# A fused mixer layer on eight cores: the second row block of the next tile is scaled and turned ahead of the output blocks

## The chip, the cores and the metric

The kernel runs on the 8 cores of one Trainium2 chip. Each core works on its own part of the batch with the same program and no traffic between cores. The time is device microseconds of the slowest core. A core has TensorE (matmuls), VectorE, ScalarE, GpSimd, and SyncE, whose program here only issues DMAs; all its DMAs stand in one queue, and GpSimd's in another.

## The reference

One decoder layer over x of shape (32, 2048, 1024):

```python
h = rmsnorm(x, g_pre)
proj = h @ w_in                      # 1024 -> 2048
val, gate = proj[..., :1024], proj[..., 1024:]
y_pool = pool_mixer(val[..., :384])  # causal window means 2, 4, 8, 16, then a map
y_ssm = s5_mixer(val[..., 384:768])  # diagonal complex state space, gelu, GLU
y_att = memory_attention(val[..., 768:], mem)   # 4 heads into 256 memory tokens
y = concatenate([y_pool, y_ssm, y_att]) * silu(gate)
x = x + rmsnorm(y @ w_out, g_post)
```

## The kernel before

A core has 4 sequences of 2048 positions, cut into 8 tiles of 1024 positions, tile 0 to tile 7. A tile is 8 row blocks of 128 positions. A row block of the input, called a front, goes through these stages: SyncE loads it (`load_front`, L372, tile `xn`), ScalarE squares and sums it (`square`, L517, tile `junk`), GpSimd raises the sum to the power -0.5 (`front_rstd`, L1311), VectorE scales it to bf16 (`h_scale`, L883, tile `hb`), and SyncE turns it with a transposing DMA into the tile of turned rows (`turn_x`, L403). There are three `xn` buffers and two `hb` buffers, so a load waits for the scaling of the front three before it, and a scaling for the turn of the front two before it.

Turned rows of tile n lie in slot n % 2: slot 0 is `slot_a`, slot 1 is part of `late`. The same slot later takes the output blocks of that tile, at buffer j % 4 for block j (buffer 3 is in `late` in both cases). This ties the front of tile n+1 to the output of tile n-1, as both use one slot.

Step n (1 to 7) of the program does the projections, the state space part and the attention of tile n, mixed with the 8 output blocks of tile n-1, and then the gates of tile n. An output block j of tile n-1 goes through: 16 matmuls on TensorE (`out_half`, L1636), square and two small operations on ScalarE (`out_square`, `out_rstd`, L575 to L584), a scaled copy on VectorE (`out_norm`, L989, here "norm j"), a DMA on GpSimd's queue that adds the rows of x to it (`residual`, L1324, "residual j"), and the store on SyncE's queue (`store`, L383, "store j"). Norm j for j of 4 and more waits until store j-4 has landed:

```python
if j >= 4:
    e.wait_ge(out_st[k].sem, out_st[k].at(n, j - 4))
```

TensorE's matmuls of output block j wait for norm j-2, whose bank in PSUM they take over, and the first two gate chunks of tile n (`gate_chunk`, whose matmuls are at L1442) for norms 6 and 7.

The order of everything is written out by hand in each engine's program. F is the list of fronts of tile n+1 in the order 6, 7, 0, 1, 2, 3, 4, 5, so F0 is row block 6, F1 is row block 7, F2 is row block 0 and so on. `advance(f)` on SyncE is the turn of f and then the load of the front three after it, so `advance` of F1 loads F4. The turn of F2 waits for the landing of store 4, since it writes where that block lay. Step 7 has no next tile, so F is empty there. In steps 2, 4 and 6 a new sequence begins, and the keys and values of its memory are computed as well.

Of the kernel before, what the change touches and what calls it, by code (L numbers as in the profile page):

```python
# [59 lines left out]
def build_nc(NB, L):  # L60
# [24 lines left out]
    with contextlib.ExitStack() as es:  # L85
# [126 lines left out]
        def order(n):  # L212
            return (6, 7, 0, 1, 2, 3, 4, 5) if n else tuple(range(8))

        def of_tile(n):
            f = [("x", n, j) for j in order(n)]
            return f if tiles[n][1] else f + [("m", tiles[n][0], j) for j in range(2)]
# [49 lines left out]
        def by_pe(front):  # L267
            return front[1] == 0

        def xk(q):  # L270
            return q if q < 8 else q % 3
# [61 lines left out]
        def rows(d, n, j):  # L333
            b, i = tiles[n]
            return d[b, i * T:(i + 1) * T, :].rearrange("(m j) d -> j m d", j=Q)[j]
# [21 lines left out]
        def mem_area(b):  # L357
            return Area((late[:, 10256:11280] if b == 0 else SB.base[:, 0:1024]).bitcast(BF16))

        def sync_program(e):  # L360
# [3 lines left out]
            def load_front(front):  # L364
                q = fpos[front]
                kind, n, j = front
                if q >= 11:
                    e.wait_ge(fr_h.sem, fr_h.at(*fronts[q - 3]))
                elif q >= 8:
                    e.wait_ge(fr_h.sem, fr_h.at(*fronts[q % 3]))  # L370
                src = rows(x_d, n, j) if kind == "x" else mem_d[n, j * 128:(j + 1) * 128, :]
                e.dma_start(out=xb[xk(q)].v([[1, 1024]]), in_=src).then_inc(x_ld[xk(q)].sem, 16)  # L372
# [4 lines left out]
            def store(n, j):  # L377
                k = j % 4
                if n + 1 < N:
                    e.wait_ge(x_add[k].sem, x_add[k].at(n, j))  # L380
                else:
                    e.wait_ge(o_x.sem, o_x.at(j))
                e.dma_start(out=rows(out_d, n, j), in_=ons[n % 2][k].v()).then_inc(out_st[k].sem, 16)  # L383

            def turn_x(front):
                q = fpos[front]
                kind, n, j = front
                e.wait_ge(fr_h.sem, fr_h.at(*front))
                if kind == "m":
                    e.wait_ge(pool_g.sem, pool_g.at(n * NT - 1, 2))  # L390
                    e.wait_ge(out_st[3].sem, out_st[3].at(n * NT - 2, 7))
                    e.dma_start_transpose(out=mem_area(n).v([[256, 8], [1, 128]], off=128 * j),
                                          in_=hb[q % 2].v([[128, 8], [1, 128]])).then_inc(x_t[q % 2].sem, 16)
                    return
                if n == 1 and j == 6:
                    e.wait_ge(kmm.sem, kmm.at(2))
                    e.wait_ge(k_cp.sem, k_cp.at(5))
                    e.wait_ge(w3_cp.sem, w3_cp.at(1))
                elif n > 1 and j < 6:
                    e.wait_ge(out_st[j // 2].sem, out_st[j // 2].at(n - 2, j // 2 + 4))  # L400
                elif n > 1:
                    e.wait_ge(gmm.sem, gmm.at(n - 2, 7))
                e.dma_start_transpose(out=hTs[n % 2].v([[128, 8], [1, 128]], off=1024 * j),  # L403
                                      in_=hb[q % 2].v([[128, 8], [1, 128]])).then_inc(x_t[q % 2].sem, 16)

            def turn_u(n, c):
                if c == 0:
                    e.wait_ge(um_cp.sem, um_cp.at(n, order(n)[7]))
                    e.wait_ge(glu_mm.sem, glu_mm.at(n - 1, 5))
                e.dma_start_transpose(out=Ug[c].v([[128, 8], [1, 128]]),  # L410
                                      in_=Um[n].v([[128, 8], [1, 128]], off=1024 * c)).then_inc(u_t[c].sem, 16)

            def load_next(front):
                if fpos[front] + 3 < len(fronts):
                    load_front(fronts[fpos[front] + 3])
# [36 lines left out]
            def advance(front):  # L452
                turn_x(front)
                load_next(front)
# [5 lines left out]
            for n in range(1, N):  # L460
                F = of_tile(n + 1) if n + 1 < N else []
                advance(of_tile(n)[7])
                for c in range(3):
                    turn_u(n, c)
                for f in of_tile(n)[8:]:
                    advance(f)
                for f in F[:1]:
                    advance(f)
                store(n - 1, 0)
                store(n - 1, 1)  # L470
                for f in F[1:2]:
                    advance(f)
                store(n - 1, 2)
                store(n - 1, 3)
                for f in F[2:3]:
                    load_next(f)
                store(n - 1, 4)
                store(n - 1, 5)
                for f in F[2:3]:
                    turn_x(f)  # L480
                store(n - 1, 6)
                for f in F[3:4]:
                    advance(f)
                store(n - 1, 7)
                for f in F[4:7]:
                    advance(f)
# [346 lines left out]
        def vector_program(e):  # L833
# [41 lines left out]
            def h_scale(front):  # L875
                q = fpos[front]
                o = 4 * (q % 3)
                if q >= 2 and by_pe(fronts[q - 2]):
                    e.wait_ge(fr_t.sem, fr_t.at(*fronts[q - 2]))
                elif q >= 2:  # L880
                    e.wait_ge(x_t[q % 2].sem, x_t[q % 2].at(*fronts[q - 2]))
                e.wait_ge(fr_r.sem, fr_r.at(*front))
                e.tensor_scalar(out=hb[q % 2].v(), in0=xb[xk(q)].v([[1, 1024]]), scalar1=st_in.v([[1, 1]], off=o + 1),  # L883
                                scalar2=32.0, op0=ALU.mult, op1=ALU.mult).then_inc(fr_h.sem, 1)

            def u_copy(n, j):
                e.wait_ge(umm.sem, umm.at(n, j))
                if n > 0 and j == order(n)[0]:
                    e.wait_ge(att_g.sem, att_g.at(n - 1, 1))
                e.tensor_copy(out=Um[n].v([[128, 24], [1, 16]], off=16 * j),  # L890
                              in_=pA.v([[16, 24], [1, 16]], off=512 * (j % 2))).then_inc(um_cp.sem, 1)

            def glu_mult(n, u):
                e.wait_ge(glu_t.sem, glu_t.at(n, u))
                if u > 1:
                    e.wait_ge(ssm_g.sem, ssm_g.at(n, u - 2))
                o = 0 if u % 2 else 1032
                e.scalar_tensor_tensor(out=TT.v([[1, 512]], off=o + 516), in0=TT.v([[1, 512]], off=o), scalar=1.0,  # L898
                                       in1=glu_bank(n, u).v([[1, 512]]), op0=ALU.add, op1=ALU.mult
                                       ).then_inc(glu_m.sem, 1)  # L900
# [263 lines left out]
            F = 12  # L1164
# [92 lines left out]
            for n in range(1, N):  # L1257
                F = of_tile(n + 1) if n + 1 < N else []
                now = of_tile(n)[6 if n == 1 else 7:]
                for p, j in enumerate(order(n)):  # L1260
                    if p < 6:
                        glu_mult(n - 1, p)
                    u_copy(n, j)
                    if p % 2 == 1 and p // 2 < len(now):
                        h_scale(now[p // 2])
                window_sum(n - 1, 2)
                pool_gate(n - 1, 2)
                state(n, 0)
                if tiles[n][1] == 0:
                    V_copy(tiles[n][0])  # L1270
                for f in F[:1]:
                    h_scale(f)
                out_norm(n - 1, 0)
                out_norm(n - 1, 1)
                att_scale(n, 0)
                carry_in(n, 1)
                rotate_in(n, 1, 0)
                out_norm(n - 1, 2)
                rotate_in(n, 1, 1)
                out_norm(n - 1, 3)  # L1280
                att_scale(n, 1)
                for f in F[1:2]:
                    h_scale(f)
                scans(n, 1)
                out_norm(n - 1, 4)
                rotate_out(n, 1, 0)
                out_norm(n - 1, 5)
                att_scale(n, 2)
                rotate_out(n, 1, 1)
                out_norm(n - 1, 6)  # L1290
                for f in F[2:3]:
                    h_scale(f)
                att_scale(n, 3)
                out_norm(n - 1, 7)
                gate_phase(n)
# [664 lines left out]
```

## Time and profile before

| | us |
|---|---|
| median of 3 runs | 953.08 |
| lowest and highest run | 950.39, 954.1 |
| profiled execution, its own time | 959.63 |
| its span on the slowest core, core 3 | 958.1 |
| TensorE busy on core 3 | 901.0 (94%) |
| VectorE busy | 680.7 (71%) |
| ScalarE busy | 625.8 (65%) |
| GpSimd busy | 183.4 (19%) |

The page and the trace are those of core 3. The spans of all cores run from 945.4 to 958.1 us. A row such as "A <- B" of the waits says that engine A stood idle until B was done. The number in brackets behind an instruction of a timeline is the idle time of its engine before it, with what ended it. The DMA share of a stretch is the mean busy share of the core's 16 DMA engines; it can come out a little over 1, since packets overlap.

### The profile page before, as it was taken

To read this page: it belongs to the slowest core of one execution; us is meant where nothing else is said; L and a number is where in the kernel's file an instruction comes from. 1 tells how busy PE (TensorE), PEld (TensorE's weight loads), DVE (VectorE), ACT (ScalarE), POOL (GpSimd) and SP (SyncE) were. 2 spreads that over 40 slices of the span, in tenths; PEclk is the share of its full clock that TensorE was granted. 3 is DMA by queue.
4 is the path that set the end of the run, shared out by engine and by line. 5 is a ranking of instruction groups with operands and counts; after the bars stand their busy time and mean duration, and the time that the engine had idled before them with its cause. 6 is when DMAs were issued, how large, how long until landed. Compare 5 with 4: busy or idle time off the path is not lost.

```text
span 958.1 us, 16671 instructions; the slowest of 8 cores (945.4 to 958.1 us)
## 1 busy us (share of the span) xinstructions
PE 901.0 (94%) x5520; PEld 441.8 (46%) x5520; DVE 680.7 (71%) x791; ACT 625.8 (65%) x911; POOL 183.4 (19%) x227
## 2 busy tenths in 40 slices
PE   1899888999999999998999999998999999999996
PEld 0575244544555445444555445443555444544542
DVE  4875758666975778666876768666877668667857
ACT  6677686368845786377755796377664787267754
POOL 1501402212131111212030111211041120301030
PEclk9998789999999999999999999999999999999999
DMA  8935607449745895368956897449845795229344
GB/s 244 245 76 180 109 14 185 100 107 218 192 114 118 175 226 150 67 124 189 206 108 114 167 239 154 67 101 194 205 117 100 154 245 140 45 42 216 95 176 177
DMA packets 124596, 141.24 MB, mean 147 GB/s; under 512 B 91808, under 2 KB 96608, under 8 KB 124512
## 3 DMA queue, kind: packets, MB, share of 16 engines
q1 hardware_dynamic: 113568, 107.01, 43.1%
q0 software_dynamic: 10800, 33.10, 20.1%
q8 instruction: 46, 0.75, 0.3%
q14 instruction: 38, 0.31, 0.1%
q10 hardware_dynamic: 144, 0.07, 0.0%
HBM read 88.57 MB, written 33.55 MB: 127 GB/s over the span
## 4 chain that ended last, share of the span: by engine, by line
PE 75%; DMA 13%; DVE 4%; issue 3%; ACT 3%; SPq 1%; POOL 1%; DVEq 0%; ACTq 0%; POOLq 0%
PE ps_all L1442 35%; PE ps_all L1636 15%; PE ps_all L1419 8%; PE ps_all L1435 7%; DMA out<-slot_a 4%; DMA wkv<-w_kv 2%; DMA out<-late 2%; PE ps_all L1576 2%; DMA xn<-x 2%; DMA slot_a<-x 1%; DMA late<-x 1%; PE ps_all L1504 1%; PE ps_all L1554 1%; PE ps_all L1480 1%; PE ps_all L1529 1%
## 5 line engine op out<-in xcount | busy, mean ns | idle before, releaser
L1636 PE MATMUL ps_all<-late,Gt 128*128 128x512 bf16 x1024 | 231.5, 380 | 0.2
L1442 PE MATMUL ps_all<-slot_a,wi 128*128 128x512 bf16 x832 | 190.8, 386 | 3.4 <-ACT wi L708 1.3
L1442 PE MATMUL ps_all<-late,wi 128*128 128x512 bf16 x832 | 185.9, 381 | 7.6 <-DVE slot_a L989 7.6
L1636 PEld LDWEIGHTS ps_all<-late,Gt 128*128 128x128 bf16 x1024 | 95.6, 98 | 124.7 <-issue 17.3
L1442 PEld LDWEIGHTS ps_all<-late,wi 128*128 128x128 bf16 x832 | 80.0, 98 | 103.0 <-issue 10.1
L1442 PEld LDWEIGHTS ps_all<-slot_a,wi 128*128 128x128 bf16 x832 | 80.5, 99 | 99.9 <-issue 10.9
L1311 POOL TENSOR_TENSOR st_in<-st_in,small 128x1 f32<-128x1 f32 x72 | 56.2, 780 | 278.4 <-ACT junk L517 278.3
L575 ACT ACTIVATE junk<-ps_all 128x1024 bf16<-128x1024 f32 x64 | 65.5, 1024 | 56.6 <-PE ps_all L1636 55.5
L989 DVE SCALAR_TENSOR_TENSOR late<-ps_all,st_out,gpost 128x1024 f32<-128x1024 f32 x40 | 51.3, 1282 | 47.0 <-ACT st_out L584 34.5
L517 ACT ACTIVATE junk<-xn 128x1025 bf16<-128x1025 f32 x67 | 70.7, 1056 | 15.2 <-DMA xn<-x 14.6
L1318 POOL TENSOR_TENSOR Gt<-late,Gt 128x512 bf16<-128x512 f32 x48 | 57.0, 1189 | 117.6 <-DVE late L898 117.5
L1435 PE MATMUL ps_all<-Ug,wg 128*128 128x512 bf16 x288 | 71.0, 384 | 2.4 <-ACT Ug L594 2.4
L632 ACT ACTIVATE Gt<-ps_all 128x1024 bf16<-128x1024 f32 x48 | 48.8, 1022 | 35.0 <-PE ps_all L1442 34.9
L898 DVE SCALAR_TENSOR_TENSOR late<-late,ps_all 128x512 f32<-128x512 f32 x48 | 32.9, 686 | 53.9 <-ACT late L531 48.5
L531 ACT ACTIVATE late<-ps_all 128x512 f32<-128x512 f32 x48 | 28.6, 595 | 54.5 <-PE ps_all L1435 54.3
L883 DVE TENSOR_SCALAR hb<-xn,st_in 128x1024 bf16<-128x1024 f32 x67 | 60.5, 904 | 5.0 <-POOL st_in L1311 4.9
L964 DVE TENSOR_TENSOR late<-late,csT 128x1032 f32<-128x1032 f32 x48 | 59.0, 1229 | 4.2 <-DVE late L942 2.6
L989 DVE SCALAR_TENSOR_TENSOR slot_a<-ps_all,st_out,gpost 128x1024 f32<-128x1024 f32 x24 | 30.8, 1283 | 43.5 <-ACT st_out L584 26.2
L556 ACT ACTIVATE PY<-ps_all 128x1024 bf16<-128x1024 f32 x60 | 60.5, 1009 | 1.1 <-PE ps_all L1554 1.0
L942 DVE TENSOR_TENSOR_SCAN late<-late 128x516 f32<-128x516 f32 x48 | 56.5, 1218 | 2.2 <-DVE late L935 2.2
L620 ACT ACTIVATE ld<-Up 96x1040 bf16<-96x1040 bf16 (+1 forms) x48 | 51.0, 1062 | 3.7 <-DVE PY L1006 2.7
L1324 POOL DMA_DIRECT2D late<-x x32 | 27.7, 866 | 127.9 <-DVE late L989 127.9
(155 smaller groups left out, 1267.9 us busy)
## 6 DMA issues: line engine op xcount, KB each, us to landing
xn<-x SPq DMA_DIRECT2D x59, 512.0 KB, 4.8
out<-late SPq DMA_DIRECT2D x40, 512.0 KB, 5.5
late<-x POOLq DMA_DIRECT2D x32, 512.0 KB, 8.1
slot_a<-x POOLq DMA_DIRECT2D x24, 512.0 KB, 7.7
out<-slot_a SPq DMA_DIRECT2D x24, 512.0 KB, 5.9
Gt<-w_in SPq DMA_DIRECT2D x9, 512.0 KB, 18.4
xn<-mem SPq DMA_DIRECT2D x8, 512.0 KB, 5.2
wi<-x SPq DMA_DIRECT2D x8, 512.0 KB, 9.9
```

The source lines that it names most:

```text
L517: e.activation(out=junk.v([[1, 1025]]), in_=xb[xk(q)].v(), func=AF.Square, accum_out=st_in.v([[1, 1]], off=4 * (q % 3))).then_inc(fr_sq.se ...
L556: e.activation(out=exp_rows(n, u).v([[1, 1024]], off=1024 * mc), in_=score_bank(n, mc).v(), func=AF.Exp).then_inc(pexp.sem, 1)
L575: e.activation(out=junk.v([[1, 1024]]), in_=out_bank(n, j).v(), func=AF.Square, accum_out=st_out.v([[1, 1]], off=4 * (j % 2))).then_inc(o_ ...
L883: e.tensor_scalar(out=hb[q % 2].v(), in0=xb[xk(q)].v([[1, 1024]]), scalar1=st_in.v([[1, 1]], off=o + 1), scalar2=32.0, op0=ALU.mult, op1=A ...
L942: e.tensor_tensor_scan(out=g.v(), data0=T3.v(), data1=g.v(), initial=0.0, op0=ALU.mult, op1=ALU.add).then_inc(scan.sem, 1)
L964: e.tensor_tensor(out=p2, in0=ir, in1=cs, op=ALU.mult).then_inc(rout.sem, 1)
L989: e.scalar_tensor_tensor(out=ons[n % 2][k].v(), in0=out_bank(n, j).v(), scalar=st_out.v([[1, 1]], off=o + 2), in1=gpost.v(), op0=ALU.mult, ...
L1318: e.tensor_tensor(out=gv, in0=TT.v([[1, 512]], off=516 if u % 2 else 1548), in1=gv, op=ALU.mult).then_inc(ssm_g.sem, 1)
L1419: ins = e.matmul(pA.v([[1, 384]], off=512 * (j % 2)), lhsT=hTs[n % 2].v([[1, 128]], off=j * 1024 + dc * 128), rhs=wi.v([[1, 384]], off=dc ...
L1435: ins = e.matmul(glu_bank(n, u).v([[1, 512]], off=512 * half), lhsT=wg.v([[1, 128]], off=ct * 768 + oc * 128), rhs=Ug[ct].v([[1, 512]], of ...
L1442: ins = e.matmul(bank.v([[1, 512]], off=512 * h), lhsT=wi.v([[1, 128]], off=dc * 2048 + col), rhs=hTs[n % 2].v([[1024, 4], [1, 128]], off= ...
L1636: ins = e.matmul(out_bank(n, j).v([[1, 512]], off=512 * h), lhsT=Gt.v([[1, 128]], off=c * 1024 + j * 128), rhs=wo.v([[1, 512]], off=c * 10 ...
```

## The change

On SyncE, `advance` of F1 moves ahead of store 0, so the turn of F1 and the load of F4 are issued right behind those of F0. The stores 0 to 5 then stand in a row. The load of F5, which stood ahead of store 4, and the turn of F2, which stood behind store 5, are now one `advance` behind store 5. On VectorE the scaling of F1 moves from behind norm 3 to behind the scaling of F0, ahead of norm 0. TensorE, ScalarE and GpSimd keep their order.

```diff
@@ sync_program, step n
-                for f in F[:1]:
+                for f in F[:2]:
                     advance(f)
-                store(n - 1, 0)
-                store(n - 1, 1)
-                for f in F[1:2]:
+                for j in range(6):
+                    store(n - 1, j)
+                for f in F[2:3]:
                     advance(f)
-                store(n - 1, 2)
-                store(n - 1, 3)
-                for f in F[2:3]:
-                    load_next(f)
-                store(n - 1, 4)
-                store(n - 1, 5)
-                for f in F[2:3]:
-                    turn_x(f)
                 store(n - 1, 6)
                 for f in F[3:4]:
                     advance(f)
@@ vector_program, step n
-                for f in F[:1]:
+                for f in F[:2]:
                     h_scale(f)
                 out_norm(n - 1, 0)
                 out_norm(n - 1, 1)
...
                 att_scale(n, 1)
-                for f in F[1:2]:
-                    h_scale(f)
                 scans(n, 1)
```

SyncE's queue in step 1, from the turn of F0 to that of F3, as a difference; the steps 3 and 5 have the same order, and the steps 2, 4 and 6 too with `late` for `slot_a`. `hb0` holds F0 and F2, `hb1` holds F1 and F3; `out<-slot_a` and `out<-late` are stores.

```order
 L403 DMA_TRANSPOSE slot_a<-hb0 128x8x128
 L372 DMA xn0<-x 128x1024
-L383 DMA out<-slot_a 128x1024 x2
 L403 DMA_TRANSPOSE slot_a<-hb1 128x8x128
 L372 DMA xn1<-x 128x1024
-L383 DMA out<-slot_a 128x1024
+L383 DMA out<-slot_a 128x1024 x3
 L383 DMA out<-late 128x1024
-L372 DMA xn2<-x 128x1024
 L383 DMA out<-slot_a 128x1024 x2
 L403 DMA_TRANSPOSE slot_a<-hb0 128x8x128
+L372 DMA xn2<-x 128x1024
```

The turn and the load of the second front stand ahead of the first two stores now, and no load stands between stores.

VectorE in step 1 before, from the last but one operation ahead of norm 3 to norm 4. L883 is the scaling of F1, L942 the two scans of the state, L989 a norm, L1006 the scaling of attention rows.

```order
L935 TENSOR_TENSOR late<-late 128x4x128
L989 SCALAR_TENSOR_TENSOR late<-ps_all,st_out,gpost 128x1024
L1006 TENSOR_TENSOR PY<-ps_all,ld 128x512
L883 TENSOR_SCALAR hb<-xn,st_in 128x1024
L942 SCALAR_TENSOR_TENSOR late<-late 128x516 x2
L989 SCALAR_TENSOR_TENSOR slot_a<-ps_all,st_out,gpost 128x1024
```

The same engine and step in the changed program, at the place that the scaling moved to, ahead of norms 0 and 1. The lines are 8 lower: L875 is the scaling, L981 a norm, L998 the scaling of attention rows.

```order
L958 TENSOR_TENSOR late<-late 128x512
L960 TENSOR_TENSOR Hc<-late 128x4
L875 TENSOR_SCALAR hb<-xn,st_in 128x1024 x2
L981 SCALAR_TENSOR_TENSOR slot_a<-ps_all,st_out,gpost 128x1024 x2
L998 TENSOR_TENSOR PY<-ps_all,ld 128x512
```

Two scalings stand there, those of F0 and F1, where one stood before.

## Rows read from the trace of the kernel before

**Rows 1.** Cores: span from first to last instruction, mean granted TensorE clock.
```profile
core 1: 951.5 us, clock 0.981
core 2: 950.9 us, clock 0.983
core 3: 958.1 us, clock 0.982
...
core 7: 952.4 us, clock 0.985
```

**Rows 2.** TensorE's waits for VectorE, core 3: total us, times, longest.
```profile
PE ps_all L1442 <- DVE slot_a L989: 7.6, 3, 4.7
...
PE ps_all L1442 <- DVE late L989: 0.9, 2, 0.5
```

**Rows 3.** The same waits on core 1.
```profile
PE ps_all L1442 <- DVE slot_a L989: 1.1, 1, 1.1
```

**Rows 4.** The same waits on core 7.
```profile
PE ps_all L1442 <- DVE slot_a L989: 3.7, 2, 2.9
...
PE ps_all L1442 <- DVE late L989: 1.4, 1, 1.4
```

**Rows 5.** Chain that ended last, step 5: start us, us, what.
```profile
651.94 14.08 DMA out<-slot_a
...
667.62 5.16 PE ps_all L1442 x16
```

**Rows 6.** Timeline of SyncE's queue, step 5: start us, us, instruction, tiles.
```profile
629.68 1.22 SPq L403 DMA_TRANSPOSE slot_a<-hb  x1
...
641.76 4.43 SPq L383 DMA_DIRECT2D out<-slot_a  x2
648.22 2.05 SPq L403 DMA_TRANSPOSE slot_a<-hb  x1
650.36 0.54 SPq L372 DMA_DIRECT2D xn<-x  x1
...
668.20 0.34 SPq L372 DMA_DIRECT2D xn<-x  x1
668.63 1.00 SPq L383 DMA_DIRECT2D out<-slot_a  x2
```

**Rows 7.** Timeline of VectorE, step 5; in brackets the idle before.
```profile
628.81 0.75 DVE L883 TENSOR_SCALAR hb<-xn,st_in 128x1024 bf16<-128x1024 f32 x1
632.23 1.28 DVE L989 SCALAR_TENSOR_TENSOR slot_a<-ps_all,st_out,gpost 128x1024 f32<-128x1024 f32 x1 [2.67 <-ACT st_out L584]
...
650.34 1.28 DVE L989 SCALAR_TENSOR_TENSOR slot_a<-ps_all,st_out,gpost 128x1024 f32<-128x1024 f32 x1
...
666.19 1.28 DVE L989 SCALAR_TENSOR_TENSOR slot_a<-ps_all,st_out,gpost 128x1024 f32<-128x1024 f32 x1 [8.00 <-DMA out<-slot_a]
```

**Rows 8.** Timeline of TensorE, step 5.
```profile
653.35 3.63 PE L1636 MATMUL ps_all<-late,Gt 128*128 128x512 bf16 x16
```

**Rows 9.** Stretches of core 3: us, busy of engines, clock, DMA share, GB/s.
```profile
629.00:642.00 13.00, 13.00 (x79) 5.49 (x78) 6.04 (x9) 10.00 (x19) 1.74 (x2) 1.00 0.70 125
304.00:313.00 9.00, 9.00 (x44) 3.59 (x42) 2.86 (x5) 6.37 (x9) 0.00 (x0) 1.00 0.35 87
650.00:666.00 16.00, 12.95 (x86) 5.58 (x84) 7.39 (x10) 12.99 (x24) 2.75 (x3) 1.00 1.07 238
```

**Rows 10.** Issue of residual 0, step 5 (window at 634.0): KB, us to landing.
```profile
slot_a<-x POOLq DMA_DIRECT2D x1, 512.0 KB, 7.6
```

**Rows 11.** Issue of store 0, step 5 (window at 641.7).
```profile
out<-slot_a SPq DMA_DIRECT2D x1, 512.0 KB, 5.3
```

**Rows 12.** Issue of the second load, step 5 (window at 650.36).
```profile
xn<-x SPq DMA_DIRECT2D x1, 512.0 KB, 11.8
```

**Rows 13.** Issue of store 2, step 7 (window at 870.8).
```profile
out<-slot_a SPq DMA_DIRECT2D x1, 512.0 KB, 4.7
```

**Rows 14.** Timeline of ScalarE, step 5: the square of row block 3.
```profile
686.96 1.06 ACT L517 ACTIVATE junk<-xn 128x1025 bf16<-128x1025 f32 x1
```

## The prediction

> **What bounds the kernel now.** I read the cores first, because the time is that of the slowest. Core 3 is 5.7 us behind the next, core 7, and cores 1 and 2 follow at 951.5 and 950.9 [rows 1]. Then I read what TensorE waits for on core 3. Its waits for an output norm (VectorE, L989) ahead of a gate chunk (L1442) are 7.6 us in 3 places and 0.9 us in 2, together 8.5 us [rows 2]. Core 1 has 1.1 us of them [rows 3], core 7 has 5.1 us [rows 4]. So TensorE sets the pace nearly everywhere, and this one wait is what sets core 3 apart.
>
> The chain that ended last says why the norm is late. In step 5 it goes through one store that took 14.08 us from issue to landing, and only after it comes the gate chunk at 667.62 [rows 5]. The store is number 2 (of output block 2); norm 6 writes the buffer it reads, and had been idle 8.00 us for it when it started at 666.19 [rows 7].
>
> SyncE's queue shows what lies ahead of that store: the turn of F1 issued at 648.22 and a load at 650.36, 1.6 us before the store at 651.94 [rows 5, 6]. That load alone took 11.8 us to land [rows 12], and the DMA engines are full from 650 to 666 (share 1.07) [rows 9]. In step 7 there is no next tile, so no turn and no load; there store 2 landed in 4.7 us [rows 13]. That is the control that the trace itself holds.
>
> **The change, part by part.** It touches steps 1 to 6; step 7 has no next tile.
>
> *The scaling of F1 on VectorE* at 628.81 took 0.75 us [rows 7]. It now runs right behind that of F0, ahead of norm 0. Norm 0 had 2.67 us of idle ahead of it in step 5 [rows 7], so 0.75 us costs nothing there; without that cover it would be 6 x 0.75 = 4.5 us of VectorE, and TensorE would feel it only where it waits for a norm. F1's data is ready: it was loaded a step earlier and its square is taken during the pool chunks. Where the scaling stood before, the scans and norm 4 behind it come 0.75 us sooner.
>
> *The turn of F1 and the load of F4* go with it, from 648.22 and 650.36 to right behind the turn of F0 at 629.68 and its load [rows 6], some 2 us after it. They are the same transfers, so nothing is saved in bytes; what counts is what they lie beside. Their work: in step 2 the stretch from 304 to 313 holds just one such pair, a turn and a load, at a share of 0.35, so 9 x 0.35 = 3.2 us of all 16 engines [rows 9]. Between 629 and 642 the share is 0.70 over 13 us, so 3.9 us are free [rows 9]. They fit, barely. In the worst case the whole 3.2 us is put on residual 0, which took 7.6 us [rows 10], and then on store 0, which took 5.3 us after 641.8 and so landed near 647.1 [rows 6, 11]. Norm 4 waits for that landing. It started at 650.34 [rows 7], and would start 0.75 us sooner, so 2.5 us of slip are free; norm 4 ended at 651.6 and the output block that needs its bank started at 653.35 [rows 8], which gives 1.7 us more. A slip up to 4.2 us costs nothing, and my bound for it is 3.2 us. Cost from below 0, from above 0; I take 0. In steps 2, 4 and 6 the scaling comes earlier against norm 0, as the quiet stretch from 304 to 313 shows, and the pair lies in it.
>
> *Store 2* then has an empty queue ahead. TensorE stood idle 4.7 us before 667.62, the longest wait of [rows 2], so it was ready at 662.9, and norm 6 takes 1.28 us [rows 7]: the store must land by 661.6, that is within 9.7 us of 651.94. The bounds are 4.7 us as in step 7 [rows 13] and 14.08 - 3.2 = 10.9 us, if only the engines' own work for the pair is gained. At the first the wait is gone; at the second 1.2 us of the 4.7 us is left here, and the other four waits, all smaller than 3.2 us, are gone. I take the first, with up to 1 us left, since step 7 has the same residuals and stores around it.
>
> *Stores 4 and 5* no longer stand behind the load of F5, which waited for F2's scaling behind norm 6 and went at 668.20; the stores followed at 668.63 [rows 6]. They now go when their residuals land, in front of residuals 6 and 7. Behind stores 2 and 3 in one queue they can't delay these, and norms 6 and 7 don't wait for them.
>
> *The load of F5 and the turn of F2* now wait for stores 4 and 5 on SyncE, and the turn for the landing of store 4. Who waits for the load is ScalarE's square of that block at 686.96 [rows 14]. Even if it went a whole crowded store of 14.08 us later than 668.20, at 682.3, a landing as quick as the 4.7 us of [rows 13] would still be in time. Priced at 0, and if it ever is late the scaling and the turn of F5 have the rest of the gate phase.
>
> **The sum**, on the profiled execution (958.1 us of span in 959.63 us, so 1.5 us around it): core 3 loses its waits of 8.5 us and the slow matmuls behind the long wait: the 16 at 667.62 took 5.16 us [rows 5] against 3.63 us for 16 others of the same size [rows 8], 1.5 us. 958.1 - 8.5 - 1.5 = 948.1. But then core 3 is not the slowest: core 7 comes to 952.4 - 5.1 = 947.3, core 1 to 951.5 - 1.1 = 950.4, core 2 is at 950.9 before any gain. So the slowest ends at about 950.5 and the time at 952.0, which is 7.6 us less than the profiled execution.
>
> The median of the runs, 953.08, is already 6.5 us under the profiled execution. Either their slowest core had few of these waits, and then 952.0 is nearly where they are and 1.1 us is gained; or it had as many, and the whole 7.6 us comes off, 945.5. The three runs spread over 3.7 us, about as much as cores differ in these waits, which speaks for some waits in most of them, so a gain of two to three microseconds. I predict **950.5 us**.
>
> A measurement of this kernel can tell about 0.5% from no change, which is 948.3 to 957.8 us.
>
> **The rivals.**
>
> *The full price comes off the median too:* the runs without profile also hold 7.6 us of waits. 953.08 - 7.6 = 945.5. For it: the store needs to be late only by some microseconds, in any core. Against it: core 1 reached 951.5 with only 1.1 us of waits, so a run whose time is 950.39 can't have held many. Chance 0.15.
>
> *No effect:* the DMA engines are as full as before from 650 to 666, since stores 4 and 5 come forward into the room of the pair, with their 512 KB each, and the residual of block 6 meets them. Store 2 then takes 10.9 us or more and norms are late as before: 953. Against it: they queue behind store 2. Chance 0.12.
>
> *Slower:* the wait moves from norm 6 to norm 4. The pair on SyncE's queue halves the rate of residual 0, which comes from GpSimd's queue, for all of its 7.6 us; it lands 7.6 us later, and 7.6 - 4.2 = 3.4 us of it reach TensorE in each of the steps 1, 3 and 5, 10.2 us. On the forecast that is 960.7. It decides once the slip is over 4.2 us, and is slower by over 0.5% from a slip of 4.2 + (957.8 - 950.5) / 3 = 6.6 us. For it: a load beside residuals took 11.8 us [rows 12]. Against it: the 3.9 us of free engine time. Chance 0.07. The Trainium skill ("DMA: Bandwidth & Descriptors", section "Queues, rings and completion order") says that each DMA engine goes round robin between the queue rows that have work, a packet at a time; by that rule residual 0 is held to part of the engines as long as the pair lasts, which is this rival, and by it alone the sum would be the 960.7 us. The trace agrees that two queues slow each other, with the 11.8 us of that load.
>
> **How the numbers follow.** The forecast, waits gone and a small gain in the median, has 0.66, with 948.5 to 952.5 as its own range. Faster by over 0.5%: the full price, 0.15, and the lower tail of the forecast, 0.05, make 0.20. Slower: 0.07. Same: 0.73. The range reaches down into the full price and up over no effect, 946.5 to 954.5, and leaves out half of the first and all of the slower case.
>
> **What would show it.** In the changed profile store 2 of step 5 lands within 4.7 to 9.7 us, norm 6 has at most 1 us of idle that a store ended, and TensorE's waits for L989's successor ahead of a gate chunk are under 1.5 us on every core. The turn of F1 stands right behind the load of F3 in SyncE's queue. Residual 0 of the odd steps takes 7.6 to 10.8 us, and norm 4 has no wait for a store that reaches TensorE. The cores then differ only by what they had when step 1 began. I am wrong if norm 4 waits and TensorE with it, if store 2 is still over 9.7 us, or if the load of F5 makes ScalarE wait.

## The result, and the profile after

The changed kernel takes 951.05 us (median of 21 runs), the kernel before 954.38 us beside it (median of 21 runs, more than the three that stood ahead of the prediction). The ratio is 0.9954, with a 95% interval of 0.9939 to 0.997, so 0.46% faster, at the edge of what I had said a measurement could tell. In some executions a whole die runs slower: every ratio here leaves them out, and where they shift a median by over 0.5 us, the median without them stands in brackets behind it.

The cores of the changed kernel, spans in us and mean granted clock, against [rows 1]:

```profile
core 1: 944.4 us, clock 0.986
core 2: 944.7 us, clock 0.983
core 3: 950.0 us, clock 0.981
...
core 6: 943.1 us, clock 0.988
core 7: 944.7 us, clock 0.986
```

Core 3 is 8.1 us shorter and still the slowest. Of TensorE's waits for a norm (now L981) ahead of a gate chunk, 8.5 us on core 3 and 5.1 us on core 7 before [rows 2, 4], not one is left on any core. A norm waits for a store in a single place of all cores and steps (norm 6 on core 2 in step 3, 3.0 us), and TensorE doesn't feel it. SyncE's queue in step 5, against [rows 6]:

```profile
628.41 1.22 SPq L403 DMA_TRANSPOSE slot_a<-hb  x1
629.74 0.50 SPq L372 DMA_DIRECT2D xn<-x  x1
630.40 1.22 SPq L403 DMA_TRANSPOSE slot_a<-hb  x1
631.72 0.51 SPq L372 DMA_DIRECT2D xn<-x  x1
641.29 9.73 SPq L383 DMA_DIRECT2D out<-slot_a  x3
654.80 0.33 SPq L383 DMA_DIRECT2D out<-late  x1
658.87 4.13 SPq L383 DMA_DIRECT2D out<-slot_a  x2
663.86 1.96 SPq L403 DMA_TRANSPOSE slot_a<-hb  x1
665.91 1.25 SPq L372 DMA_DIRECT2D xn<-x  x1
```

The second turn and load went at 630.40 and 631.72. The three stores merged in the row at 641.29 are 0, 1 and 2; store 2 is the last of them, at 650.6. Its time to landing, from a window at its issue, against the 14.08 us of [rows 5] and the 4.7 us of step 7 in [rows 13]:

```profile
out<-slot_a SPq DMA_DIRECT2D x1, 512.0 KB, 6.3
```

VectorE in step 5, norms 4 and 6, with the idle ahead of them in brackets, against [rows 7]:

```profile
649.07 1.28 DVE L981 SCALAR_TENSOR_TENSOR slot_a<-ps_all,st_out,gpost 128x1024 f32<-128x1024 f32 x1 [0.65 <-ACT st_out L576]
...
658.04 1.28 DVE L981 SCALAR_TENSOR_TENSOR slot_a<-ps_all,st_out,gpost 128x1024 f32<-128x1024 f32 x1 [1.13 <-ACT st_out L576]
```

Both wait for ScalarE's statistics, as norm 0 did before; no store ends an idle time there. TensorE at the gate chunks of step 5:

```profile
661.06 0.62 PE L1519 MATMUL ps_all<-W,late 64*128 64x128 bf16 x16
661.61 3.63 PE L1432 MATMUL ps_all<-late,wi 128*128 128x512 bf16 x16
```

The chunk (the second line) has no idle ahead of it and takes 3.63 us, where it took 5.16 us behind the wait [rows 5].

What is left between the cores is the start. The first matmul group of step 1, on core 3 and then on core 6:

```profile
161.67 1.45 PE L1425 MATMUL ps_all<-Ug,wg 128*128 128x512 bf16 x6 [2.76 <-ACT Ug L586]
```

```profile
155.98 1.24 PE L1425 MATMUL ps_all<-Ug,wg 128*128 128x512 bf16 x5 [2.11 <-ACT Ug L586]
```

That is 5.7 us of the 6.9 us by which their spans differ. From that group to the end all eight cores of the changed kernel take 787.2 to 788.9 us; in the kernel before it was 787.4 us on core 0, which had none of these waits, to 799.4 us on core 3.

### The profile page after: what moved, and what is told of

Same layout as the page of the kernel before. It is cut to its first block, busy times and chain, and to the rows that moved or that the text cites. A ratio compares the mean times of both kernels' runs of the same rounds, so it can differ in the third digit from the quotient of the medians.

```text
span 950.0 us, 16671 instructions; the slowest of 8 cores (943.1 to 950.0 us)
## 1 busy us (share of the span) xinstructions
PE 901.2 (95%) x5520; PEld 443.1 (47%) x5520; DVE 679.9 (72%) x791; ACT 624.9 (66%) x911; POOL 176.5 (19%) x227
## 4 chain that ended last, share of the span: by engine, by line
PE 87%; ACT 3%; DMA 3%; DVE 3%; issue 2%; SPq 1%; POOL 0%; ACTq 0%; DVEq 0%; POOLq 0%
PE ps_all L1432 35%; PE ps_all L1626 24%; PE ps_all L1409 8%; PE ps_all L1425 7%; PE ps_all L1566 3%; PE ps_all L1544 2%; DMA csT<-x 2%; PE ps_all L1494 1%; PE ps_all L1519 1%; PE ps_all L1512 1%; PE ps_all L1470 1%; PE ps_all L1732 1%; DMA Gt<-w_in 1%; PE ps_all L1657 1%; PE ps_all L1651 1%
## 5 line engine op out<-in xcount | busy, mean ns | idle before, releaser
L1301 POOL TENSOR_TENSOR st_in<-st_in,small 128x1 f32<-128x1 f32 x72 | 49.7, 690 | 281.2 <-ACT junk L509 281.1
L981 DVE SCALAR_TENSOR_TENSOR late<-ps_all,st_out,gpost 128x1024 f32<-128x1024 f32 x40 | 51.2, 1281 | 37.7 <-ACT st_out L576 37.7
L875 DVE TENSOR_SCALAR hb<-xn,st_in 128x1024 bf16<-128x1024 f32 x67 | 60.0, 903 | 5.7 <-POOL st_in L1301 5.7
L1026 DVE TENSOR_TENSOR_SCAN SA<-Up,ld 128x1040 f32<-128x1040 bf16 x16 | 37.2, 2324 | 23.4 <-ACT ld L612 22.2
L981 DVE SCALAR_TENSOR_TENSOR slot_a<-ps_all,st_out,gpost 128x1024 f32<-128x1024 f32 x24 | 30.8, 1283 | 29.5 <-ACT st_out L576 29.5
## 6 DMA issues: line engine op xcount, KB each, us to landing
Gt<-w_in SPq DMA_DIRECT2D x9, 512.0 KB, 17.8
```

Of the source, the lines that this page charges most:

```text
L981: e.scalar_tensor_tensor(out=ons[n % 2][k].v(), in0=out_bank(n, j).v(), scalar=st_out.v([[1, 1]], off=o + 2), in1=gpost.v(), op0=ALU.mult, ...
```

## The experiments

Theory A is that of the prediction: what lies ahead of store 2 in SyncE's queue makes it late, and the change takes away just that. The rivals were that the stores 4 and 5, freed from behind the load of F5, bring the gain, or the 0.75 us on VectorE. Diffs are against the changed kernel unless they say otherwise. The runs were taken in three groups on three chips, on which the kernel before took 952.4, 957.05 (956.0) and 954.02 us; so compare the ratios, each against the kernel before on the same chip.

### Which half of the change

Only the pair of F1 moved; the rest of SyncE's order as before:

```diff
                 for f in F[:2]:
                     advance(f)
-                for j in range(6):
+                for j in range(4):
                     store(n - 1, j)
                 for f in F[2:3]:
-                    advance(f)
+                    load_next(f)
+                store(n - 1, 4)
+                store(n - 1, 5)
+                for f in F[2:3]:
+                    turn_x(f)
```

> Only the second front is moved (scaling, turn and load ahead of output block 0); the load of F5 stays ahead of store 4 and the turn of F2 behind store 5, as before. Theory A (an empty queue ahead of store 2 is the whole gain): 951.0 us, ratio 0.995 to 0.997, no wait of TensorE for norms 6 and 7 on any core. Rival B (stores 4 and 5 no longer held behind the load of F5 are what counts): 954 us, ratio 0.998 to 1.002, waits for norm 6 of several us on some cores.

Measured: 950.48 us, ratio 0.998 (0.9968 to 0.9991). The waits are gone but for 0.4 us on core 5. The ratio is short of the 0.995 to 0.997 that I expected. I ran it once more on one chip with the changed kernel.

> The run in which only the second front is moved and the stores 4 and 5 keep their place, again, beside the changed kernel on one chip. Both without waits for norms 6 and 7: the same time within 0.2%, ratio 0.995 to 0.998 of before.

> The changed kernel beside that run: ratio 0.995 to 0.998 of before, the same as the run with only the second front moved, within 0.2%.

Measured: 950.37 us, ratio 0.997 (0.9949 to 0.999), and the changed kernel 950.95 us, ratio 0.9968 (0.9948 to 0.9987). They are the same within their intervals. So the whole gain lies in moving F1, and the stores in a row add nothing that can be told.

Only the stores moved, against the kernel before:

```diff
                 for f in F[1:2]:
                     advance(f)
-                store(n - 1, 2)
-                store(n - 1, 3)
+                for j in range(2, 6):
+                    store(n - 1, j)
                 for f in F[2:3]:
-                    load_next(f)
-                store(n - 1, 4)
-                store(n - 1, 5)
-                for f in F[2:3]:
-                    turn_x(f)
+                    advance(f)
```

> Only the stores are moved together (2 to 5 in a row, then turn of F2 and load of F5); scaling, turn and load of F1 stay where they were. Theory A: no gain, 954 us, ratio 0.998 to 1.002; in step 5 store 2 still takes 10 us or more, and the waits of TensorE for norm 6 sum to over 10 us over the 8 cores (25.2 us before). Rival B: the gain is here, 951 us, and the waits are gone.

Measured: 953.11 us (951.82), ratio 1.0006 (0.9989 to 1.0023). No gain, as A says, and rival B falls. The waits of TensorE in its profile were only 3 us over the 8 cores, on cores 1 and 3, not the over 10 us I had written, and store 2 took 8.0 us in the median of cores and steps, and 7.3 to 9.3 us in step 5, where I had written 10 us or more. How much of these waits one execution has varies.

### Only the scaling moved, and only the load moved

SyncE's order of before, with VectorE's new order:

```diff
-                for f in F[:2]:
+                for f in F[:1]:
                     advance(f)
-                for j in range(6):
-                    store(n - 1, j)
+                store(n - 1, 0)
+                store(n - 1, 1)
+                for f in F[1:2]:
+                    advance(f)
...
```

> Only the scaling of F1 on VectorE is moved; SyncE's order is that of before, so the turn of F1 goes right behind store 1, some 2 us sooner than before. Theory A: a part of the gain only, since the pair is still ahead of store 2: it lands about 2 us sooner, so of the waits (4.7 us at most before) those under 2 us go and the longest shrink by 2 us: 952 to 953 us, ratio 0.997 to 0.999. Rival C (VectorE's 0.75 us ahead of the scans is what counts): 951 us with store 2 as slow as before.

Measured: 959.9 us, ratio 1.0087 (1.0057 to 1.0116). I had forecast a part of the gain, and it is slower than the kernel before. On core 2 TensorE waits 11.0 us for norms, on core 7 9.3 us. Four of the 48 turns of F1 (8 cores, steps 1 to 6) took over 10 us, up to 17.5 us.

The load of F4 early, the turn of F1 between stores 1 and 2:

```diff
-                for f in F[:2]:
+                for f in F[:1]:
                     advance(f)
-                for j in range(6):
+                for f in F[1:2]:
+                    load_next(f)
+                store(n - 1, 0)
+                store(n - 1, 1)
+                for f in F[1:2]:
+                    turn_x(f)
+                for j in range(2, 6):
                     store(n - 1, j)
```

> As the change, but the turn of F1 goes between stores 1 and 2, and only its load (of F4) stays ahead of store 0. Theory A1 (the 512 KB load is the main thing ahead of store 2): 951 us, store 2 of step 5 within 9 us, no waits. Theory A2 (the turn with its many small packets is the main thing): store 2 of step 5 takes 9 to 12 us, some waits stay, 952 to 953 us.

Measured: 963.37 us (958.49), ratio 1.0083 (1.0049 to 1.0116). Neither A1 nor A2 had this. Its profile shows one core, 6, at 965.5 us, and all others under 948. SyncE's and then GpSimd's queue of that core in step 1:

```profile
210.88 3.69 SPq L383 DMA_DIRECT2D out<-slot_a  x2
214.73 1.40 SPq L403 DMA_TRANSPOSE slot_a<-hb  x1
223.53 0.34 SPq L383 DMA_DIRECT2D out<-slot_a  x1
233.82 0.33 SPq L383 DMA_DIRECT2D out<-late  x1
```

```profile
214.10 0.85 POOL L1320 DMA_DIRECT2D slot_a<-x  x1 [5.93 <-DVE slot_a L987]
216.66 0.85 POOL L1320 DMA_DIRECT2D late<-x  x1 [1.71 <-DVE late L987]
```

The turn was issued at 214.73, 0.6 us behind residual 2. Its window gives the time to landing:

```profile
slot_a<-hb SPq DMA_TRANSPOSE x1, 18.1
```

18.1 us, where a turn in a quiet stretch takes 3.1 us. While it lasted, the DMA engines counted as busy and moved little (last two columns, share and GB/s):

```profile
214.00:232.00 18.00, 17.79 (x106) 7.68 (x108) 11.42 (x14) 13.81 (x28) 4.45 (x5) 1.00 1.10 101
```

Behind it store 2 landed at 238.9, and norm 6 and the gate chunk waited for it:

```profile
239.02 1.28 DVE L987 SCALAR_TENSOR_TENSOR slot_a<-ps_all,st_out,gpost 128x1024 f32<-128x1024 f32 x1 [11.20 <-DMA out<-slot_a]
```

```profile
240.45 5.82 PE L1438 MATMUL ps_all<-late,wi 128*128 128x512 bf16 x16 [8.14 <-DVE slot_a L987]
```

This is a new cause, and the run with only the scaling moved met it too. With F1 scaled early, SyncE issues the turn as soon as store 1 is out, and store 1 goes when residual 1 has landed, in the same microsecond in which GpSimd issues residual 2. In the kernel before the turn waited for the scaling behind norm 3, and so went 3.5 us behind residual 2 and 0.9 us behind residual 3. On core 3 in step 5 residual 3 went at 647.29, the turn at 648.22 [rows 6]:

```profile
647.29 0.91 POOL L1324 DMA_DIRECT2D late<-x  x1 [1.40 <-DVE late L989]
```

None of the 48 turns of F1 took over 9.3 us there, so a residual issued 0.9 us ahead of the turn did not bring the long ones.

### Turn or load, and where

The turn early, the load between stores 1 and 2:

```diff
-                for f in F[:2]:
+                for f in F[:1]:
                     advance(f)
-                for j in range(6):
+                for f in F[1:2]:
+                    turn_x(f)
+                store(n - 1, 0)
+                store(n - 1, 1)
+                for f in F[1:2]:
+                    load_next(f)
+                for j in range(2, 6):
                     store(n - 1, j)
```

> As the change, but the load of F4 goes between stores 1 and 2 and only the turn of F1 stays ahead of store 0 (the mirror of the run in which only the load went early, 963 us, where a turn took 18.1 us beside residuals). Theory D (the turn beside residuals is what clogs the queue, the load hardly matters): 950 to 951.5 us, ratio 0.996 to 0.998 of before, store 2 of every step within 9.7 us, no waits. Rival E (anything issued between stores 1 and 2 clogs it): 953 us or more, waits for norm 6 as in that run.

Measured: 951.76 us, ratio 0.9944 (0.992 to 0.9968). The load alone at the same place costs nothing in time: store 2 took 6.7 us in the median and 9.3 us at most. TensorE waits for norm 6 on three cores, 2.5 us together, where I expected no waits. Rival E falls.

The pair between stores 2 and 3:

```diff
-                for f in F[:2]:
+                for f in F[:1]:
                     advance(f)
-                for j in range(6):
+                for j in range(3):
+                    store(n - 1, j)
+                for f in F[1:2]:
+                    advance(f)
+                for j in range(3, 6):
                     store(n - 1, j)
```

> As the change, but turn of F1 and load of F4 go between stores 2 and 3. Store 2 is then free of them and norm 6 in time; store 3, which norm 7 and the second gate chunk wait for, is behind them. Theory D: turns take over 10 us again, store 3 is late, norm 7 waits and TensorE waits ahead of the second gate chunk: 952 to 960 us. Rival (only what is ahead of store 2 matters): 951 us, no waits.

Measured: 984.93 us (982.95), ratio 1.0255 (1.0198 to 1.0312), far past my range. On core 5 TensorE waits for norm 7 in five steps:

```profile
PE ps_all L1436 <- DVE late L985: 28.5, 5, 8.1
```

Here the turn is issued behind store 2, when residual 2 has landed, which is when GpSimd issues residual 4. In 18 of the 48 steps of the 8 cores the turn of F1 took over 10 us.

The kernel before, with only the load of F4 moved behind store 3, against it:

```diff
                 for f in F[1:2]:
-                    advance(f)
+                    turn_x(f)
                 store(n - 1, 2)
                 store(n - 1, 3)
-                for f in F[2:3]:
+                for f in F[1:3]:
                     load_next(f)
```

> The kernel before, with only the load of F4 moved away: it goes behind store 3. Scaling and turn of F1 stay where they were. Theory D: the turn alone keeps most of the delay, store 2 still over 8 us often, TensorE's waits for norm 6 stay on some cores: 952 to 954 us, ratio 0.998 to 1.001. Rival F (the load of 512 KB was what store 2 waited for): 950.5 to 951.5 us, no waits.

> The changed kernel once more, beside the three others: 951 us, ratio 0.995 to 0.998 of before, no wait of TensorE for norms 6 and 7 on any core.

Measured: 951.75 us, ratio 0.9949 (0.9925 to 0.9973), beside the changed kernel at 952.79 us, ratio 0.9954 (0.9927 to 0.9981). I expected no gain for the first, and it has all of it: store 2 took 7.1 us in the median and 9.3 us at most, and TensorE waits 1.2 us for norm 6 in one place. The changed kernel's profile beside it has one such wait too, 0.5 us on core 7, where I expected none. Theory D, in the form that the turn alone clogs the queue, falls. But the load alone is not what makes store 2 late either, as the run with only the load ahead of it shows. In the medians of store 2 it is 4.7 us with neither ahead of it, 6.7 us with the load alone, 7.1 us with the turn alone and 10.0 us with both. It took over 9.7 us, the limit that the prediction works out for step 5 of core 3, 27 of 48 times with both, and not once with either alone. So to take either away is enough, as long as the turn isn't issued at a bad moment.

### The turn held back

Theory G: a turn that is issued within about a microsecond of a residual takes 10 to 18 us. Two kernels that lost time, that with only the load early and that with the pair between stores 2 and 3, were repeated with one wait more each, which delays the turn and changes no order. The repeats ran on another chip than the first runs.

```diff
                 for f in F[1:2]:
+                    e.wait_ge(scan.sem, scan.at(n, 1, 0))
                     turn_x(f)
```

> The run with only the load early (963 us) once more, with one wait added: SyncE issues the turn of F1, at the same place between stores 1 and 2, only when the first scan of VectorE in the state space part is done, some 4 us later and clear of GpSimd's issues of residuals 2 and 3. Theory G (a turn that is issued within about a microsecond of a residual takes 10 to 18 us; elsewhere 3 to 8): later is faster: 951 to 952 us, no turn of F1 over 10 us, waits for norm 6 mostly gone. Rival H (what counts is only the order, the turn being ahead of store 2 and so close to it): as before 963 us or slower, since the turn is even later.

```diff
                 for f in F[1:2]:
+                    e.wait_ge(rout.sem, rout.at(n, 1, 2))
                     advance(f)
```

> The run with turn and load between stores 2 and 3 (985 us) once more, the turn held until VectorE's first rotation back is done, some 2 us later and clear of residuals 4 and 5. Theory G: no turn over 10 us; store 3 is still behind turn and load and later than in the change, but by some 3 to 6 us less than in that run: 952 to 965 us. Rival H: 985 us or slower.

Measured: the first took 951.67 us, ratio 0.9965 (0.9938 to 0.9992), where it was 1.0083 without the wait, with no turn of F1 over 10 us and 0.9 us of waits for norm 6 over all cores. The same core and the same stretch as above, where it moved 101 GB/s:

```profile
214.00:232.00 18.00, 18.00 (x110) 7.76 (x109) 12.45 (x15) 14.01 (x27) 4.17 (x5) 1.00 1.05 252
```

The turn in it, issued at 215.13, 1.4 us behind residual 3:

```profile
slot_a<-hb SPq DMA_TRANSPOSE x1, 7.7
```

The second took 964.95 us, ratio 1.0115 (1.0078 to 1.0152), where it was 1.0255, with 1 of 48 turns over 10 us (12.2 us) instead of 18; I had written none. It stays slower than the kernel before, since store 3 is still behind the pair and norm 7 behind store 3; the longest wait is now

```profile
PE ps_all L1437 <- DVE late L986: 10.9, 4, 6.8
```

on core 6. In both, doing the same thing later made the kernel faster, which rival H can't give.

The times of all turns of F1 and stores 2 and 3 (8 cores, steps 1 to 6, from issue to landing, worked out from the profiles) put the runs side by side:

| kernel | turn of F1: median, most | store 2: median, most | store 3: median, most | ratio |
|---|---|---|---|---|
| before | 7.4, 9.3 | 10.0, 14.1 | 9.7, 11.5 | 1 |
| changed | 4.6, 7.6 | 4.7, 7.3 | 6.5, 8.1 | 0.9954 |
| only the stores moved | 6.6, 8.4 | 8.0, 11.5 | 9.1, 11.2 | 1.0006 |
| only the scaling | 5.5, 17.5 | 7.2, 14.6 | 7.2, 8.7 | 1.0087 |
| load early, turn ahead of store 2 | 6.3, 18.1 | 5.0, 15.3 | 6.5, 9.2 | 1.0083 |
| the same, turn held | 7.0, 9.1 | 6.7, 9.6 | 7.3, 10.0 | 0.9965 |
| turn early, load ahead of store 2 | 4.9, 6.2 | 6.7, 9.3 | 7.0, 8.9 | 0.9944 |
| load behind store 3 | 7.7, 9.1 | 7.1, 9.3 | 7.8, 9.3 | 0.9949 |
| pair ahead of store 3 | 8.7, 14.9 | 4.8, 7.5 | 12.3, 19.6 | 1.0255 |
| the same, held | 6.5, 12.2 | 4.6, 6.4 | 9.4, 14.6 | 1.0115 |

The medians alone would mislead: with only the load early, store 2 has a median of 5.0 us and the kernel is slower than before. The time is that of the slowest core. In that profile it is core 6, 17.8 us behind the next, and its two turns of 18.1 and 15.2 us are followed by waits of TensorE for norm 6 of 8.1 and 5.9 us. Only 3 of the 48 turns took over 10 us.

## Why the prediction was right

**What bounds the kernel**: right. Store 2 behind turn and load, norm 6 behind the store, the gate chunk behind the norm. Take the pair away and nearly all these waits go: 0.4 us is left in the first run with the pair only, 0.9 us in the second, of some 25 us over the 8 cores before.

**Store 2**: I took the 4.7 us of step 7 against a bound of 10.9 us. It was 6.3 us in step 5 of core 3, and 4.7 us in the median of all, from 10.0 us. The median lost 5.3 us, more than the 3.2 us of engine work that the bound allowed for the pair.

**The scaling ahead of norm 0**: costs nothing, as forecast. The norm still waits for ScalarE, 2.0 us in step 5 instead of 2.67 us.

**The pair beside residual 0**, the rival that would have ended slower: residual 0 of step 5 took 8.4 us instead of 7.6 us, inside the 7.6 to 10.8 us forecast, and store 0 then 3.7 us instead of 5.3 us. Over all cores residual 0 of the odd steps took 7.0 to 8.8 us, in the median 7.9 us, from 6.2 us before. So it slipped by 1.7 us, where the bound was 3.2 us, and norm 4 did not wait for store 0. Here the prediction had the right answer for half of the reason: it looked only at free engine time. What also matters is that the turn, at 630.40, is 2.4 us ahead of residual 0, at 632.79. Had the two been issued together, as in the kernels that lost time, it could have taken far longer; that was not tried at this place. The prediction did not look at this gap, so that it was wide enough was luck.

**Stores 4 and 5, load of F5, turn of F2**: priced at 0, and the comparison with the pair only (950.37 against 950.95 us) says 0. The turn of F2 did get slower, from a median of 4.8 to 6.5 us with up to 13.9 us, as it now falls beside the residuals 6 and 7, but no core of the changed kernel lost time to it: none took over 788.9 us from step 1 on.

**The sum**: on the profiled execution I had the slowest core at 950.5 us, and it is at 950.0. That they agree is luck. The forecast's slowest were cores 1 and 2, at 950.4 and 950.9, and they came to 944.4 and 944.7. Core 3 was forecast at 948.1 and came to 950.0, as it began step 1 at 161.67 instead of 158.65. From there on it was 11.1 us shorter, against the 8.5 + 1.5 = 10.0 us of the sum. That part was nearly right; the start, which differs from run to run, was left out.

**The median**: this was the mis-sized term. I gave the runs 2.6 us of the profile's 7.6 us. By the medians it is 954.38 - 951.05 = 3.3 us, by the ratio 0.0046 x 954.38 = 4.4 us. The larger set of runs of the kernel before has its median 1.3 us higher than the three I had. More of these waits in the runs than I took from those three would explain it, but no profile of them shows it. The time itself, 951.05 us, lies in the forecast's own range.

**What the prediction did not have**: it took turn and load together as 3.2 us of engine work. The experiments show them to be different things. The load alone ahead of store 2 made its median 2.0 us longer (6.7 against 4.7 us), and that run kept the whole gain. A turn took 3.1 us alone and up to 18.1 us beside a residual, according to when the residual was issued.

## What to carry to other kernels

A store that frees a buffer should have nothing ahead of it in its queue that the stretch doesn't need, and a step of the program in which that traffic is missing tells what moving it away is worth. Before an early enabling of a DMA (a scaling moved forward, a wait dropped), work out at which moment it will then be issued, and beside which other queue's issue: in this kernel three plausible partial versions were 0.8% to 2.6% slower, and holding the transposing DMA back by a few microseconds turned one of them into a gain of 0.35% and more than halved the loss of another. For a time that is the maximum over cores, look at the longest case over all cores and steps, not at the median.

## What the runs showed of the hardware

Turns by the moment of the nearest residual on GpSimd's queue, over the profiles of all 14 runs (the kernel before, the changed one and the twelve that followed) and their 8 cores, from 190 to 900 us (worked out from issues and landings):

| turns | count | median us | 9 in 10 under | most | over 10 us |
|---|---|---|---|---|---|
| a residual issued from 0.75 us before to 1.75 us after the turn | 458 | 7.0 | 12.8 | 18.1 | 96 |
| a residual in flight or soon issued, but none in that time | 811 | 5.7 | 7.7 | 12.2 | 2 |

With a residual issued within 0.25 us of the turn it was 36 of 71 turns over 10 us. The edges of the time in the first row were set after these traces had been read, where the long turns end. Against the microsecond of theory G they reach less far for a residual ahead of the turn (0.75 us) and farther for one behind it (1.75 us). Even inside them four turns of five stayed under 10 us, so theory G's "takes 10 to 18 us" was too strong.

In the runs that lost time the turn also went right behind a store of its own queue, and the added waits took it away from both. The traces tell the two apart. Of the 61 turns issued within 1.5 us behind a store, but with no residual in the time of the first row, 1 took over 10 us. Of the 147 with a residual in that time, but no store in the 1.5 us ahead, 39 did. That speaks for the residual's issue and against the store's.

The Trainium skill ("DMA: Bandwidth & Descriptors", section "Queues, rings and completion order") says that a DMA engine goes round robin between the queues it has work for, one packet at a time. By that, two queues in use should slow each other. The trace agrees as far as that goes: 7.4 us for a turn beside residuals before, though a store of its own queue was in flight too, and 3.1 us for a turn with no residual near.

Why the coincidence of the two issues makes it 18 us, with 101 GB/s moved at full engines against 252 GB/s, is not settled: the added waits and the counts show that the moment of the issue is the cause, not by which part of the chip it acts. Whether a plain load or store in GpSimd's queue would do the same to a turn was not tried.
